# The bound of the recurrence's decay moves from VectorE to GpSimd

### What does this kernel compute?

```python
r = sigmoid(block_diag_linear(x, w_a, b_a))
i = sigmoid(block_diag_linear(x, w_i, b_i))
log_a = -LRU_C * r * softplus(-lam)
a = exp(log_a)
u = sqrt(-expm1(2.0 * log_a)) * (i * x)
_, h = lax.associative_scan(combine, (a, u), axis=1)   # h[t] = a[t] * h[t-1] + u[t]
o_rnn = h * gelu(yr)
```

### What was edited?

The minimum of `aa` with one is issued on GpSimd in front of the square, in place and with the same signal `cap`. The scan, which reads `aa` on VectorE, waits for `cap`.

```diff
         def scan(s, i):
             r = i % 4
             e.wait_ge(*ev("root", s, i))
+            e.wait_ge(*ev("cap", s, i))
             e.wait_ge(*ev("mid", s, i))
...
-            if kind == "E":
-                for ct in range(4 * i, 4 * i + 4):
-                    e.wait_ge(*ev("aa", s, ct))
-                    e.tensor_scalar(out=aa[ct % 4], in0=aa[ct % 4], scalar1=1.0, scalar2=None, op0=ALU.min).then_inc(*up("cap", s, ct))
...
             if kind == "E":
                 for ct in range(4 * i, 4 * i + 4):
+                    e.wait_ge(*ev("aa", s, ct))
+                    e.tensor_scalar(out=aa[ct % 4], in0=aa[ct % 4], scalar1=1.0, scalar2=None, op0=ALU.min).then_inc(*up("cap", s, ct))
                     e.wait_ge(*ev("cap", s, ct))
                     e.tensor_tensor(out=rr[ct % 4], in0=aa[ct % 4], in1=aa[ct % 4], op=ALU.mult).then_inc(*up("rr_p", s, ct))
```

### What did one profiled run look like?

One profiled execution on the slowest core, in us unless ns is written; L12 is line 12 of the kernel. 1 busy time (PEld: TensorE's weight loads), 2 busy tenths in 40 slices (PEclk: granted clock), 3 DMA queues, 4 the chain that ended last, 5 costly groups with the idle time before them and its releaser, 6 DMA issues.

```text
span 2354.6 us, 48475 instructions; the slowest of 8 cores (2340.5 to 2354.6 us)
## 1 busy us (share of the span) xinstructions
PE 2235.0 (95%) x14329; PEld 1103.2 (47%) x14602; DVE 1209.8 (51%) x2123; ACT 1373.7 (58%) x2351; POOL 635.2 (27%) x740
## 2 busy tenths in 40 slices
PE   6999988999999988999999999999999999999999
PEld 2455433444444434455455455555555545544444
DVE  5677588878887874444343344334324332332322
ACT  4566466676767666465655656656666566663111
POOL 4676445544444342011001102002101101111200
PEclk9999999999999999999999999999999999999999
DMA  6787634646454155484655555646556536544543
GB/s 206 198 224 215 126 94 102 142 114 138 100 145 116 54 165 157 133 237 146 177 192 161 151 172 171 187 155 197 159 176 190 164 118 210 162 136 158 193 153 125
DMA packets 191145, 372.12 MB, mean 158 GB/s; under 512 B 14853, under 2 KB 105774, under 8 KB 172464
## 3 DMA queue, kind: packets, MB, share of 16 engines
q1 hardware_dynamic: 183920, 334.92, 45.3%
q0 software_dynamic: 6976, 34.08, 9.1%
HBM read 329.88 MB, written 90.18 MB: 178 GB/s over the span
## 4 chain that ended last, share of the span: by engine, by line
PE 72%; DVE 12%; issue 6%; ACT 4%; DMA 3%; POOL 2%; DVEq 0%; SPq 0%; ACTq 0%; POOLq 0%
PE bank L1109 18%; PE bank L1119 17%; PE bank L997 9%; PE bank L1010 5%; PE bank L766 5%; PE bank L1075 4%; DVE s_cv L1480 4%; PE bank L845 3%; PE bank L893 2%; PE bank L902 2%; DVE s_ii L1568 2%; PE bank L1099 2%; DVE s_rr L1564 2%; DMA s_xs<-x 1%; DVE s_h2T L1664 1%
## 5 line engine op out<-in xcount | busy, mean ns | idle before, releaser
L1337 ACT ACTIVATE s_PT<-bank 128x512 bf16<-128x512 f32 (+1 forms) x1120 | 629.2, 565 | 472.1 <-PE bank L1010 329.6
L1109 PE MATMUL bank<-s_h2T,s_wsl 128*128 128x512 bf16 x1957 | 514.9, 380 | 10.8 <-DVE s_h2T L1664 6.2
L1119 PE MATMUL bank<-s_uT,s_wsl 128*128 128x512 bf16 x1965 | 507.0, 379 | 4.1
L997 PE MATMUL bank<-s_qT,s_kTr 80*128 80x512 bf16 (+1 forms) x1120 | 409.7, 366 | 4.7 <-DMA s_qT<-s_mskT 3.2
L1010 PEld LDWEIGHTS bank<-s_Vr,s_PT 128*128 128x128 bf16 x4144 | 271.0, 97 | 262.1 <-issue 23.2
L1010 PE MATMUL bank<-s_Vr,s_PT 128*128 128x65 bf16 x4144 | 308.8, 193 | 11.2 <-ACT s_PT L1337 10.8
L1899 POOL TENSOR_TENSOR s_uT<-s_rl 128x512 bf16<-128x512 f32 x80 | 83.5, 1044 | 571.7 <-ACT s_rl L1357 571.7
L1109 PEld LDWEIGHTS bank<-s_h2T,s_wsl 128*128 128x128 bf16 x2048 | 168.3, 98 | 136.7 <-issue 9.6
L1694 DVE TENSOR_TENSOR s_uT<-s_rl 128x512 bf16<-128x512 f32 x176 | 126.4, 718 | 204.8 <-ACT s_rl L1357 204.6
L1119 PEld LDWEIGHTS bank<-s_uT,s_wsl 128*128 128x128 bf16 x2048 | 168.1, 98 | 133.1 <-issue 3.3
L1357 ACT ACTIVATE s_rl<-bank 128x512 f32<-128x512 f32 x256 | 152.4, 596 | 131.6 <-PE bank L1109 130.6
(11 more groups left out here) (177 smaller groups left out, 2832.4 us busy)
## 6 DMA issues: line engine op xcount, KB each, us to landing
s_wsl<-wff_s SPq DMA_DIRECT2D x128, 1024.0 KB, 5.9
s_xs<-x SPq DMA_DIRECT2D x32, 512.0 KB, 8.4
t_s<-s_t SPq DMA_DIRECT2D x64, 256.0 KB, 4.3
wff_s<-wff_p POOLq DMA_DIRECT2D x16, 1024.0 KB, 14.4
s_t1r<-t_s SPq DMA_DIRECT2D x56, 256.0 KB, 3.9
s_rmr<-rm_s SPq DMA_DIRECT2D x56, 256.0 KB, 4.6
rm_s<-s_t SPq DMA_DIRECT2D x48, 256.0 KB, 2.4
s_x1T<-xT SPq DMA_DIRECT2D x44, 256.0 KB, 5.6
```

The lines of the kernel that those rows point to most:

```text
L997: e.matmul(out=bankf[b][:, 0:CH - q0], lhsT=kTr[gi % 2][0:80, o:o + 128], rhs=qT[c % 2][0:80, h, q0:CH], start=True, stop=True).then_inc(* ...
L1109: m = e.matmul(out=bankf[b], lhsT=wsl[sl % 4].rearrange("p (a b) -> p a b", a=8)[:, i, (f % 4) * 128:(f % 4 + 1) * 128], rhs=h2T[:, i, :], ...
L1119: m = e.matmul(out=bankf[b], lhsT=wsl[sl % 4].rearrange("p (a b c) -> p a b c", a=2, b=16)[:, dt % 2, i, :], rhs=uT[:, i, :], start=(i == ...
L1337: e.activation(out=PT[ns % 6][:, 0:CH - q0], in_=bankf[where["S", c, h, kt]][:, 0:CH - q0], func=AF.Exp).then_inc(*up("ex", c, h, kt))
```

### How long did it take before?

| what | before |
|---|---|
| time, median of 3 | 2356.11 us |
| profiled execution, its time | 2356.2 us |
| its span on the slowest core | 2354.6 us |
| TensorE matmul busy | 2235.0 us (95%) |
| VectorE busy | 1209.8 us (51%) |
| ScalarE busy | 1373.7 us (58%) |
| GpSimd busy | 635.2 us (27%) |
| chain that ended last | TensorE 72%, VectorE 12%, issue 6%, ScalarE 4%, DMA 3%, GpSimd 2% |

### What happened to the run time?

Change in run time: +3.8%.

The changed kernel took 2446.28 us (median) against 2356.44 us: ratio 1.0378, 95% interval 1.0359 to 1.0396. That is 90 us slower, outside the predicted range.

A forecast was written before the change was run, and what follows sets the result against it. TensorE was taken to set the span. Root slips of 0 to 19 us over sixteen groups, about half hidden and a little given back by VectorE, summed to +3 us: 2359 us, range 2350 to 2374.

The forecast's parts named there:

- VectorE's freed time: VectorE loses 64 minima of about 0.9 us but starts only about 0.2 us earlier, waiting for ScalarE's first tap.
- the way in which the loss comes: GpSimd's longer chain ends at 605.9 to 607.1 instead of 604.20; fourth root and ScalarE's next first tap slip.
- the strongest way to slower: GpSimd's minimum takes as long as its square: roots slip 2.6 us per group, nothing hides it, +42 us, about 2398.
- the minimum's duration: One minimum on GpSimd, taken as 0.6 to 0.9 us; the one-input cast took 0.61 us.
- unfavourable case: Minimum as long as the square, about 1.24 us: roots slip 2.6 us in each of 16 groups, +42 us.
- the length of the chain: Four minima and four squares on GpSimd from 598.5 us: 7.4 to 8.6 us, ending at 605.9 to 607.1.
- the slip of the fourth root: ScalarE's fourth root, starting at about 605.97, slips by 0 to 1.2 us; sixteen groups make 0 to 19 us.
- the way from ScalarE to TensorE: Only moving the convolution's bf16 cast (TensorE waits 16.9 us) or the convolutions behind it can move the end.
- about half of the slip: In about half of the sixteen groups the next tap waits for TensorE anyway, which hides the slip.
- the prediction's sum: Sixteen groups' slips of 0 to 19 us, partly hidden, less a little for lower VectorE contention: +3 us.

### Why was the prediction wrong?

**The main cause.** The minimum on GpSimd takes 1.49 us by itself and 1.63 us on average, in front of each square. It stretches the chain from the end of a group's first exponential to the end of its last square from 5.9 to 12.6 us (mean of the 16 groups of one core). ScalarE runs its queue in the order written: it waits 87.4 us for squares in the midst of its square roots, the evacuations behind the roots come late, and on the slowest core TensorE stands idle 55 us longer and runs its matmuls 38 us longer at a lower granted clock (0.91 instead of 0.99). That the loss comes from GpSimd's added work is shown by a kernel in which VectorE keeps its minimum and GpSimd makes a second one: 2446.98 us, the same as the change's 2446.28. That most of it goes through the roots is shown by squaring first and bounding afterwards, with nearly the same GpSimd work: 2391.7 us, about 64% of the loss gone (50 to 78% by the interval), and the roots wait 0.2 us.

**Right: VectorE's freed time is worth almost nothing.** The prediction said that VectorE would only wait for ScalarE's first convolution tap instead. With the minimum made by no engine the kernel took 2351.75 us, a gain of 0.25%, where 64 minima had kept VectorE busy 52 us; its waits for that tap rose from 16.7 to 92.2 us.

**Right in its first half: the way in which the loss comes.** The prediction followed the longer chain to the late squares, the late fourth root, and the late first tap behind it in ScalarE's queue. It also named this as the strongest way to slower.

**Wrong: the minimum's duration, the step that failed first.** It was taken as 0.6 to 0.9 us, from the bf16 cast (0.61 us), on the ground that both have one input. No row of the kernel before showed a minimum of 128x512 on GpSimd. It took 1.49 us, longer than a square alone (1.04 us), and longer than the 1.24 us at which the prediction priced a square, so even its unfavourable case, "as long as its square", was too low. The Trainium skill, in GPSIMD Engine Reference, Engine selection, says that GpSimd is about two times slower than VectorE for operations with two inputs and roughly at line rate for those with one. This trace disagrees for the minimum: 1.49 us on GpSimd against 0.43 us at best on VectorE.

**Wrong: the length of the chain.** Four minima and four squares were put at 7.4 to 8.6 us. In one group of the changed kernel they took 12.4 us: the minima 6.4 us (2.4 to 3.6 predicted), the squares 5.5 us (5.0 predicted), and 0.5 us lay between the passes, for which there was no term. While VectorE ran its convolution and its scan, squares took 1.45 and 1.99 us and one minimum 1.92 us. The Trainium skill, in SBUF — State Buffer, Who interferes with whom, says that a VectorE instruction with two SBUF inputs contends with a GpSimd instruction that reads SBUF, and that such contention is an exclusive lock. The trace agrees in that squares which overlap VectorE's two-input passes take 0.4 to 0.95 us longer than the 1.04 us of those beside which VectorE stood still; a minimum that had started before the convolution took its usual 1.48 us beside it, and no run isolated the effect.

**Wrong: the slip of the fourth root.** The prediction gave it 0 to 1.2 us in each group, and 2.6 us in the unfavourable case (its own rows give 1.1 and 2.45). That root started 7.0 us after the end of the first exponential before and 12.7 us after it in the changed kernel (means of 16 groups of one core): a slip of 5.7 us, 91 us in all. The prediction hid about half of the slip. That was not far off: squaring first took the slip away and returned about 57 us of the 91 (2.41% of 2356), if the parts of the loss simply add. With the measured slip and half of it hidden, the prediction's sum would have come to about +45 us, an estimate from these rows.

**Wrong: the way from ScalarE to TensorE, and the clock.** The prediction held that only what moves the bf16 cast of the convolution, or the convolutions behind it, can move the end. TensorE's wait for that cast fell from 16.9 to 3.2 us. What rose, from 6.9 to 71.7 us, were its waits for ScalarE's GeLU, which frees the bank that the next matmuls write; that such evacuations would come late too was left out. Of the 92.6 us by which the stretch grew on one core, 38 us are matmuls at the lower granted clock, for which the prediction had no term.

**The rest, 36% of the loss,** is what GpSimd's longer block still costs when the roots are on time; the prediction had no term for it either. Where it goes is read from waits and was not isolated by a run: with the squares first, ScalarE waited 58.9 us for GpSimd's products (34.6 in the kernel before), and VectorE 19.7 us for a small copy in GpSimd's queue.

### What carries over to other kernels?

Before work is moved to an engine that is idle three quarters of the time, follow the queue that waits for its result, and everything that stands in that queue behind it: here 1.5 us per pass on GpSimd, in front of ScalarE's roots and the evacuations behind them, cost 90 us, while the 52 us that VectorE gave up were worth about 6. Price the moved operation by its own row on the new engine; if there is none, a different operation's row is no bound (a cast of 0.61 us stood for a minimum of 1.49), and the range must be wide. If the work has to go there, put it behind the result that others wait for: bounding after the squares returned about 64% of the loss (it also changes what is squared, which must be allowed first).

### What did the runs show of the hardware that was not expected?

- On GpSimd a minimum of 128x512 fp32 against a constant took 1.47 to 1.49 us undisturbed, a square of the same size (a product that reads one tile twice) 1.04 us, and a cast to bf16 0.61 us: the number of inputs doesn't order them.
- TensorE's wait of 4.80 us was followed by eight matmuls in 3.57 us instead of 1.89, at a granted clock of 0.50. Over the stretch of the change, 55 us of added idle time came with 38 us of slower matmuls, so that a microsecond of waiting cost about 1.7, if the waits are what lowered the clock.
- The same minimum on VectorE, in the kernel before, took 0.41 to 0.43 us 29 times out of 64 and 1.19 to 1.26 us 34 times (core 0). Of the 34, 32 started while a square ran on GpSimd, and each of these ended 0.28 us after that square: they waited for it to end. With the minimum made by both engines, VectorE's had a median of 0.45 us and GpSimd's rose to 1.75 us on average.
